# One decoder layer on eight cores: first feed-forward pass taken tile by tile, its silu by Exp and Ln

## The diff under test

The first step (pass 0, tiles 0 to 2) gets its silu from Exp, Ln and Exp again, with one more product on VectorE. Its units go tile by tile: all five blocks for tile 0, then for tile 1, then for tile 2. For that a fifth weight slot is there from the start, and the three slots that are used again are given back only at the end of the step. The request for the memory tokens (1 MB) now follows the landing of the fifth weight block. Three starting values of the scheduler's cost model change too, which can alter the order it lays down.

```diff
     True: _steps(
-                 (0, (0, 1, 2), ALL, False), (0, (3, 4, 5), ALL, False), (0, (6, 7), ALL, True),
+                 (0, (0, 1, 2), (0,), True), (0, (0, 1, 2), (1, 2, 3, 4), False), (0, (3, 4, 5), ALL, False), (0, (6, 7), ALL, True),
...
-        self.dma_free = 0.0
+        self.dma_free = 6.0
...
-    WGX = {3: tile(("wgx", 0), AW, 4 * K, BF16)}
-    WGX.update({4 + i: tile(("wgx", i), AW + 4 * K * i, 4 * K, BF16) for i in range(nx)})
+    WGX = {3 + i: tile(("wgx", i), AW + 4 * K * i, 4 * K, BF16) for i in range(2)}
+    WGX.update({5 + i: tile(("wgx", i), AW + 4 * K * i, 4 * K, BF16) for i in range(nx)})
...
-        u_free.extend([1, 2, 3])
+        u_free.extend([1, 2, 3, 4])
...
         def release(f):
             sl = u_slot[si, f][0]
-            if sl != 3:
+            if sl not in (3, 4):
                 u_free.append(sl)
             u_fill()
...
-            group = 2 if si == 0 else 1
+            group = f1 - f0 if si == 0 else 1
...
-        dma("sp", MEMF, dr["memT"], [], [BMEMF], "memf")
+        dma("sp", MEMF, dr["memT"], [WGX[4][1]], [BMEMF], "memf")
...
-            u_free.extend(range(4, 4 + nx))
+            u_free.extend(range(5, 5 + nx))
...
+    S.free.update({"pe": 10.0, "act": 9.5, "dve": 10.8, "pool": 11.6} if late else {"pe": 5.0, "act": 6.0, "dve": 4.2, "pool": 4.2})
```

More of the change, by code:

```diff
@@ L37 @@
 STEPS = {
-    False: _steps((0, (0, 1, 2), ALL, False), (0, (3, 4), ALL, True),
+    False: _steps((0, (0, 1, 2), (0,), True), (0, (0, 1, 2), (1, 2, 3, 4), False), (0, (3, 4), ALL, True),
                   (1, (0, 1), ALL, True), (1, (2,), (0, 1), True), (1, (2, 3), (2, 3), True), (1, (3, 4), (0, 1), True),
                   (1, (4,), (2, 3), True), (1, (2, 3, 4), (4,), True)),
-    True: _steps((0, (0, 1, 2), ALL, False), (0, (3, 4, 5), ALL, False), (0, (6, 7), ALL, True),
+    True: _steps((0, (0, 1, 2), (0,), True), (0, (0, 1, 2), (1, 2, 3, 4), False), (0, (3, 4, 5), ALL, False), (0, (6, 7), ALL, True),
                  (1, (5,), ALL, True), (1, (6,), (0, 1, 2, 3), True), (1, (7,), (0, 1, 2, 3), True), (1, (6, 7), (4,), True)),
```

## What the kernel has to compute

```python
def swiglu(x, w_gate, w_up, w_down):
    return (jax.nn.silu(x @ w_gate) * (x @ w_up)) @ w_down
...
    h = x
    h = h + 0.5 * swiglu(rmsnorm(h, ffn1_norm[l]), ffn1_w_gate[l], ffn1_w_up[l], ffn1_w_down[l])
    z = rmsnorm(h, mix_norm[l]) @ w_in[l]
    c_q, c_kv, k_rope, z_pool = jnp.split(z, split_pts, axis=-1)
    a = mla_group(c_q, c_kv, k_rope, positions, ...)      # causal latent attention
    p = pool_group(z_pool, pool_w[l], pool_scale[l])      # causal pooling, windows 2, 4, 8, 16
    h = h + jnp.concatenate([a, p], axis=-1) @ w_out[l]
    h = h + memory_cross_attention(rmsnorm(h, xattn_norm[l]), rmsnorm(mem, mem_norm[l]), w_mq[l], w_mkv[l], w_mo[l])
    h = h + 0.5 * swiglu(rmsnorm(h, ffn2_norm[l]), ffn2_w_gate[l], ffn2_w_up[l], ffn2_w_down[l])
    return rmsnorm(h, final_norm)
```

## Where the time went without the edit

| | before |
|---|---|
| time, median of 3 runs | 1943.72 us (1935.36 to 2131.23) |
| profiled execution, its own time | 1938.41 us |
| span of the profiled core (core 7, late program) | 1936.8 us |
| spans of the odd cores | 1932.2 to 1936.8 us |
| spans of the even cores | 1859.0 to 1863.4 us |
| busy: PE / DVE / ACT | 1818.2 / 1036.3 / 769.5 us |
| TensorE share of the chain that ended last | 84% |

### Its profile

One profiled execution on the slowest core, in us unless ns is written; L12 is line 12 of the kernel. 1 busy time (PEld: TensorE's weight loads), 2 busy tenths in 40 slices (PEclk: granted clock), 3 DMA queues, 4 the chain that ended last, 5 costly groups with the idle time before them and its releaser, 6 DMA issues.

```text
span 1936.8 us, 26481 instructions; the slowest of 8 cores (1859.0 to 1936.8 us)
## 1 busy us (share of the span) xinstructions
PE 1818.2 (94%) x8362; PEld 783.0 (40%) x8362; DVE 1036.3 (54%) x1676; ACT 769.5 (40%) x1337; POOL 202.4 (10%) x384
## 2 busy tenths in 40 slices
PE   4899999999999999999999999999899899998996
PEld 1345444443444444444343444333343233443442
DVE  2264544375434243754667556677545766644446
ACT  4232332156320100544555434466443646533333
POOL 0021211000001010000000000000101010110210
PEclk9999999999999999999999999999999999998998
DMA  8189899424543233255422344533566255563952
GB/s 214 33 146 186 161 200 194 80 47 106 144 84 53 46 58 52 43 104 115 71 43 36 76 99 97 123 52 51 82 136 148 41 104 111 84 140 74 147 91 98
DMA packets 102173, 192.12 MB, mean 99 GB/s; under 512 B 26512, under 2 KB 51472, under 8 KB 100880
## 3 DMA queue, kind: packets, MB, share of 16 engines
q0 software_dynamic: 54720, 116.09, 38.9%
q1 hardware_dynamic: 47312, 74.26, 12.5%
HBM read 287.24 MB, written 19.14 MB: 158 GB/s over the span
## 4 chain that ended last, share of the span: by engine, by line
PE 84%; DMA 5%; ACT 4%; DVE 4%; issue 2%; SPq 0%; DVEq 0%; ACTq 0%; POOL 0%; POOLq 0%
PE ps L416 84%; ACT arena L420 4%; DVE arena L424 2%; DVE arena L434 2%; DMA arena<-wd 1%; DMA arena<-x 1%; DMA arena<-w_mqT 1%; DMA arena<-w_mkv 1%; DMA arena<-vo_s 0%; ACT L420 0%; DMA arena<-wo_s 0%; SPq L448 0%; DMA arena<-win_s 0%; ACTq L223 0%; POOL arena L448 0%
## 5 line engine op out<-in xcount | busy, mean ns | idle before, releaser
L416 PE MATMUL ps<-arena 128*128 128x512 bf16 (+5 forms) x8362 | 1818.2, 378 | 105.6 <-DVE arena L424 39.1
L416 PEld LDWEIGHTS ps<-arena 128*128 128x128 bf16 (+1 forms) x8362 | 783.0, 98 | 1140.4 <-issue 320.2
L420 ACT ACTIVATE arena<-ps 128x512 bf16<-128x512 f32 (+2 forms) x677 | 374.0, 583 | 872.8 <-PE ps L416 842.0
L424 DVE TENSOR_TENSOR arena<-ps,arena 128x512 bf16<-128x512 f32 (+1 forms) x440 | 303.5, 691 | 624.4 <-PE ps L416 341.2
L434 DVE SCALAR_TENSOR_TENSOR arena<-ps,arena 128x512 f32<-128x512 f32 (+1 forms) x454 | 307.3, 690 | 160.5 <-PE ps L416 139.1
L420 ACT ACTIVATE arena<-arena 128x512 f32<-128x512 f32 (+2 forms) x505 | 302.4, 625 | 145.0 <-PE ps L416 50.9
L424 DVE TENSOR_TENSOR arena<-arena 128x512 f32<-128x512 f32 (+8 forms) x456 | 261.1, 615 | 34.6 <-ACT arena L420 30.1
L448 POOL DMA_DIRECT2D arena<-wgu x130 | 69.0, 532 | 1097.5 <-PE ps L416 1055.2
L434 DVE SCALAR_TENSOR_TENSOR arena<-arena 128x512 bf16<-128x512 f32 (+2 forms) x236 | 161.6, 728 | 32.1 <-ACT arena L420 30.4
L448 POOL DMA_DIRECT2D arena<-wd x192 | 102.2, 534 | 527.4 <-PE ps L416 526.9
L440 ACT CAST arena<-ps 128x256 bf16<-128x256 f32 (+1 forms) x94 | 44.2, 476 | 86.6 <-PE ps L416 83.2
(11 more groups left out here) (15 smaller groups left out, 17.3 us busy)
## 6 DMA issues: line engine op xcount, KB each, us to landing
arena<-wgu POOLq DMA_DIRECT2D x130, 512.0 KB, 5.4
arena<-wd POOLq DMA_DIRECT2D x192, 160.0 KB, 3.8
arena<-win_s SPq DMA_DIRECT2D x46, 256.0 KB, 4.0
arena<-x SPq DMA_DIRECT2D x16, 512.0 KB, 5.3
arena<-x SPq DMA_DIRECT2D x8, 1024.0 KB, 16.4
arena<-wo_s SPq DMA_DIRECT2D x24, 256.0 KB, 3.1
arena<-xk_s SPq DMA_DIRECT2D x24, 256.0 KB, 3.4
arena<-vo_s SPq DMA_DIRECT2D x24, 256.0 KB, 3.4
```

Of the source, the lines that this page charges most:

```text
L416: S.add("pe", lambda e: e.matmul(out, lhsT=lhsT, rhs=rhs, start=start, stop=stop), reads, writes, cost=c)
L420: S.add("act", lambda e: e.activation(out=out, in_=in_, func=func, **kw), reads, writes, cost=0.17 + cols(out) * 0.00085, table=table)
L424: S.add(eng, lambda e: e.tensor_tensor(out=out, in0=in0, in1=in1, op=op), reads, writes, cost=c)
```

## Expected

TensorE bounds the odd cores' late program, except for early waits on x and norms. First-step gain 18 us, less 4 and 3, leaves 11 us: from some 1938 us to 1927 us, range 1911 to 1941.

## On the chip

New time over old: 0.9942, so faster.

The changed kernel takes 1926.33 us (median of 20 runs) against 1939.68 us for the kernel before (20 runs). The ratio is 0.9942, with a 95% interval of 0.9931 to 0.9953: faster by 0.58%, or about 11 us, clear of noise and within 2%. In both kernels some executions, in which the cores of a die ran at a lower clock, lie 100 us and more higher; the ratio is taken without them, the medians with them.

A forecast was written before the change was run, and what follows sets the result against it.

The forecast's parts named there:

- a gain of 18 us in the first step: First step, odd cores: units end near 83 us instead of near 101 us, 18 us earlier.
- 4 us for a late weight block or the lower clock: First step: 4 us taken back from the gain for a late weight block or some time at the lower clock.
- another 3 us for weight requests bunched at the step's end: End of the first step: reused slots requested while DMA queues are full; late down-projection weights may cost 3 us.
- The count of back-to-back units: First step: from 31.25 us, with one unit done, 14 units of 3.46 us take 48.4 us.
- the norms as TensorE work alone (3.5 us): First step: two norms of 8 matmuls at 0.22 us add 3.5 us on TensorE.
- the prediction's strongest counter-case: After the first step: bunched weight requests and the scheduler's new order stall later, ending near 1948 us, slower though within 2%.

## Looking back

### Why the prediction was right, and which of its sizes were off

**The main cause.** The kernel got faster because the first feed-forward step goes tile by tile. Before, TensorE had the work of only two weight blocks on tile 0 and then stood waiting for the norms of tiles 1 and 2; now all five blocks' units of tile 0 cover the first of these waits (a unit is the 16 gate and up matmuls of one block and one tile). The tile order with its five weight slots, put alone into the kernel before, gave 0.9925 of its time (0.9905 to 0.9946); the whole change gave 0.9942 (0.9931 to 0.9953); the change with only the tile order taken out, the five slots kept, gave 1.0011 (0.9993 to 1.003).

**The mechanism was as predicted.** The prediction said that only the start of the late program matters, that five units of one tile fill it, and that the rest of the program passes the gain on. The last gate activation of the first step, which marks the end of its units, moved on core 7 from 99.52 to 88.44 us, on core 3 from 97.97 to 88.63, and by 9 to 11 us on each of the four odd cores; the time fell by 0.58% of 1939.68 us, or 11 us. The gain went through to the end. The other kernels timed here bear this out. Their step ended earlier than before, as a mean of the odd cores, by 1.0 us (tile order taken out), 9.5 (memory tokens requested at once), 12.0 (Silu put back), 12.4 (tile order alone) and 16.5 (norm of tile 2 moved ahead); their times stood at 1.0011, 0.9935, 0.9932, 0.9925 and 0.9912 of the kernel before.

**The total was met by two sizes that missed in opposite ways.** The prediction had a gain of 18 us in the first step, took back 4 us for a late weight block or the lower clock, and another 3 us for weight requests bunched at the step's end. That the sum of 11 us was met so closely is luck.

- The first step: 18 - 4 = 14 us were forecast, 9 to 11 came. The failed term is the 4 us, in size and in cause: on core 7 the loss was 8.2 us, and an earlier start (29.85 us, where the prediction had 31.25) gave 1.4 us back. The count of back-to-back units held until 64.59 us. Then TensorE lost the 8.2 us at the change to tile 2: a wait of 2.9 us; 5.3 us for the 8 gate matmuls paced by VectorE, which take 1.7 at full pace; and 5.24 us for a unit that takes 3.46 otherwise, at the lower clock. No weight block was late on this core. The prediction counted the norms as TensorE work alone (3.5 us) and overlooked that the norm of tile 2 could come late. It wasn't late for want of x: the DMA queues had fallen still by 48 us (a share of 0.01 from 48 to 50). With the norm laid down earlier in the engines' lists, and the requests for x left as they were, the last gate activation came at 81.5 us on core 7 and 82.2 on core 3, on core 7 within 2 us of what units without gaps would give.
- The weight requests: 3 us were forecast to be lost, because the three reused gate-and-up slots would be asked for only at the step's end, when the queues are full. No such loss was seen. The program lists these requests behind the step's units, but each waits only for the last unit that reads its slot: on core 7 they went out at 76.64, 80.20 and 83.65 us, before the units ended near 90. Before the change the three requests for the next step's blocks went out at 70.56, 87.82 and 101.64 us, so two of the three now come earlier. From 85 to 300 us TensorE waited for none of these blocks on any odd core. All its waits there sum to 1.3 to 4.6 us on the four odd cores, where they had summed to 1.7 to 5.1. One new wait is among them, 3.8 us for VectorE on core 3, but the later stalls that were to eat the gain, the prediction's strongest counter-case, did not come.

**The silu by Exp and Ln was rightly given no gain.** It takes away table loads: core 7 had 6 of them in the first 100 us before, and has 1 in the first 95 us after. The timeline of ScalarE before, core 7, with one such load between a norm and a unit (start, length):

```profile
30.48 2.19 ACT L420 ACTIVATE arena<-arena 128x512 bf16<-128x512 f32 x4 [3.61 <-DMA arena<-x]
32.68 1.28 ACT L420 ACT_TABLE_LOAD   x1
33.98 0.60 ACT L420 ACTIVATE arena<-ps 128x512 bf16<-128x512 f32 x1
```

But with Silu put back alone the kernel took 0.9932 of the time of the kernel before (0.9906 to 0.9957), and its first step ended some 2 us earlier than with Exp and Ln. TensorE worked without a gap from 29.61 to 64.35 us while seven table loads ran beside it. Two of them stand in the chain that leads to the norm of tile 2, and still VectorE did that norm's first product at 64.37 us, where the three passes and two products of each unit had put it at 66.57. In time the two kernels are not told apart. The Trainium skill, page "ScalarE: Activation LUTs", section "Table sets: the hidden batching unit", says that ln and exp share one set; the single load after agrees. Its section "What ACT_TABLE_LOAD costs" gives a switch 1283 ns and a drain of about 1380 ns besides. The trace agrees on the load, 1.28 us, but not on the drain: in the rows above the activation before ends at 32.67 us (30.48 + 2.19) and the next starts at 33.98, so the whole switch cost 1.31 us here.

**The later memory request did not matter either.** Requested at once, with all else of the change kept, the kernel took 0.9935 of the time of the kernel before (0.9915 to 0.9955). One core's first step ended 2.4 us later, but the time didn't show it.

**Left open.** The scheduler's new start values were not timed alone; the tile order has the whole gain without them. That moving the norm of tile 2 ahead makes the changed kernel better still is shown for the end of the step, not beyond doubt for the time: 0.9912 (0.9881 to 0.9942) against 0.9942 (0.9931 to 0.9953).

### What to carry to other kernels

At a cold start, give the busiest engine all the work that the first arrived tile allows before it turns to the next, even if that asks for more weight slots; two blocks were too few here, five were enough. Then look at each change of tile: what stands ahead of the next tile's norm in the lists of the helping engines costs directly. Moving one norm ahead ended the step 7 us sooner here, while requesting 1 MB earlier or later changed nothing that the time showed. Before you put a price on a request that seems to come late, look up what it waits for: a slot that is listed for the step's end can be asked for as soon as its last reader is done.

### What the runs showed of the hardware that was not expected

The waits at a change of tile cost more than their own length, because the granted clock falls after them. In the changed kernel, core 7, TensorE waited 2.86 us and then did single matmuls with 0.29 us between them. The granted clock, at 1.00 until then, had a mean of 0.84 from 68 to 70 us, stood at 0.50 (1.2 GHz) from 70 to 76 us, although TensorE worked without gaps again from 72.1 us, and was back at 1.00 (2.4 GHz) from 78. The unit that fell there took 5.24 us instead of 3.46, 1.8 us on top of the waits. The kernel before shows it twice, 0.50 from 42 to 48 us and from 60 to 64 us, each time after such waits and single matmuls. With one wait of 1.35 us and no single matmuls, in the kernel with the norm moved ahead, the clock stayed at 1.00 from 60 to 80 us.
